# Expert rows added in memory by serial accumulating scatters instead of written to two places

## The chip, the cores and the metric

One Trainium2 chip, one of its cores. The metric is the device time of one execution in microseconds. The median of three runs of the kernel before is 1367.39 us (1364.63 to 1367.42).

## The reference, cut to what matters

Two transformer blocks run one after the other on 512 tokens of width 1024. The change lies at the end of the second block: a mixture of 32 experts of which each token takes two, a residual, and the last norm.

```
for e in range(N_EXPERTS):                       # 32 experts
    hid = silu(tok @ w_gate[e]) * (tok @ w_up[e])      # 1024 -> 256
    out = out + combine[:, e:e+1] * (hid @ w_down[e])  # 256 -> 1024; combine is 0 but for two experts a token
x = x + gate_f * out
return rmsnorm(x, norm_final)
```

So every token's result is its row of `x` plus the rows of two experts.

## The kernel before, in words

The program is written by hand, one instruction list for each engine, with semaphores between them. The first 1100 us (both mixers, the dense feed-forward, the router) are not touched, but for one step: near 30 us ScalarE's queue writes zeros over the buffer `y` in memory (`clear_y`, line 696, four DMAs of 1 MB).

The expert stage runs over the experts b = 0 to 31. Each has one static block of 64 token places; a token's row is held as two halves of 512 numbers, so a block is 128 partitions x 512. Tokens beyond 64 of an expert go to overflow blocks, which a loop with a run-time count (here it runs once) handles at `OVER_AT` = 16.

- **SP** streams the weights, three DMAs of 1 MB an expert, into a ring of seven slots (`expert_weights`, lines 593 to 608). The load for an expert waits until the expert seven places before it has used its slot: gate/up part by `unit_done`, down part by `m_down`. The overflow's weights take one turn of the ring between experts 15 and 16, so expert 31 takes the slot of expert 24, and expert 23 that of 16.
- **POOL** issues for every b a gather of token rows from memory (`gather`, line 1743, three buffers `XG`, two to three experts ahead) and, four experts behind, a scatter of result rows into `y` (`store`, line 1751, `scatter_rows`, line 1747). It does them in the order written in lines 1781 to 1791. Rows of unused places have an index out of bounds and are skipped. At b = 16 it runs `overflow` (line 1758): the first overflow gather, gather 17, stores 12 to 14, an empty scatter that only primes the semaphore `over_y`, then in the loop a gather and a scatter, each after a drain (lines 1772 and 1777). Gather 18 follows after this.
- **TensorE**, for every b: gate and up matmuls (line 2323), transposes of the next expert's rows (line 2311), down matmuls of the expert before (line 2341), a transpose of the hidden row (line 2330).
- **VectorE**, for every b: products of the hidden rows (lines 1517, 1518), shift and scale of the next rows (1510, 1512), the scaling of the result rows of the expert before into `YB`, two buffers (`y_static`, line 1529, and line 1527), and a copy (1523). `y_static(b)` waits on `y_out` until store b - 2 has landed, since that reads the same buffer.

`y` has two parts of 512 rows: a token's first expert writes to row t, its second to row 512 + t (constant `places`, line 2581), so no row is written twice and no scatter waits for another.

The tail. Experts 30 and 31 are not stored: TensorE puts their rows where they belong with selector matmuls straight into PSUM (`place_rows`, line 2399). SP waits for all scatters and reads `y` back, eight DMAs of 512 KB (lines 656 to 661), a chunk of 128 tokens being two of them. VectorE adds both to the residual `X` (`add_rows`, line 1584); TensorE adds `X` to PSUM through an identity matmul (`sum_rows`, line 2404); ScalarE squares and sums (line 991) and takes the root (line 993); VectorE scales (`finish`, line 1593); SP stores the chunk (line 664).

Of the kernel before, what the change touches and what calls it, by code (L numbers as in the profile page):

```python
# [12 lines left out]
F32 = mybir.dt.float32  # L13
# [3 lines left out]
ACT = mybir.ActivationFunctionType  # L17
ALU = mybir.AluOpType
AX = mybir.AxisListType

P = 128
S = 512
D = 1024
NC = S // P
# [18 lines left out]
N_EXP = 32  # L43
# [8 lines left out]
OVER_AT = 16  # L52
# [25 lines left out]
HALF = D // 2  # L78
# [3 lines left out]
def build(nc, t):  # L82

    ctx = ExitStack()
    with ctx:
# [22 lines left out]
        X = sb("x", [P, NC, D])  # L108
        IDN = sb("ident", [P, P])
        COLS = sb("cols", [P, 72])  # L110
# [6 lines left out]
        PS = ctx.enter_context(nc.psum_tensor("ps", [P, 8, 512], F32))  # L117

        def ar(off, n, rows=P):
            return AR[0:rows, off:off + n]  # L120
# [100 lines left out]
        NB, ENDA, ENDB = ar(19456, 32), ar(19488, 64), ar(19552, 64)  # L221
# [6 lines left out]
        YB = ar(16896, 1024).rearrange("p (b n) -> p b n", b=2)  # L228
        SGM, HR = ar(17920, 128), ar(18048, 128)
        HT = ar(18176, 256).rearrange("p (b n) -> p b n", b=2)  # L230
        YC = ar(0, 8192).rearrange("p (c k n) -> p c k n", c=NC, k=2)
        YBO = ar(18432, 512)
        SEL, SELF = [ar(20000, 512), ar(18944, 512)], ar(20512, 2)
        ZERO = EXPF[:, 12288:13312]
        SUM_BANK = (2, 0, 4, 6)
        YW = ar(8192, 4096).rearrange("p (c n) -> p c n", c=NC)
        TMPK = ar(18432, 1024).rearrange("p (b s) -> p b s", b=2)

        loaded = [sem("loaded0"), sem("loaded1")]
# [2 lines left out]
        stored = sem("stored")  # L242
# [198 lines left out]
        fin_x, fin_d = sem("final_x"), sem("final_done")  # L441
# [81 lines left out]
        def _(sp):  # L523
# [133 lines left out]
            sp.wait_ge(y_out[0], 16 * (N_EXP // 2 - 1))  # L657
            sp.wait_ge(y_out[1], 16 * (N_EXP // 2 - 1))
            for c in range(NC):
                for k in range(2):  # L660
                    sp.dma_start(YC[:, c, k, :], t["y"][S * k + P * c:S * k + P * c + P, :]).then_inc(chunk_in[c], 16)
            for c in range(NC):
                sp.wait_ge(fin_d, c + 1)
                sp.dma_start(t["out"][0, P * c:P * c + P, :], X[:, c, :]).then_inc(stored, 16)
# [23 lines left out]
        def _(act):  # L688
# [7 lines left out]
            def clear_y(i):  # L696
                if i == 0:
                    act.wait_ge(xg_zero, 1)
                act.dma_start(t["y"][2 * P * i:2 * P * i + 2 * P, :].rearrange("(p a) n -> p a n", a=2), ZERO.unsqueeze(1).broadcast_to([P, 2, D])).then_inc(stored, 16)

            for n in range(A0, V0):
                split_hi(act, 0, n // 2, n % 2)
# [272 lines left out]
            def gate(b, bank):  # L975

                act.wait_ge(unit_done, b + (M0 + 1))
                act.activation(SGM, PS[:, bank, 0:P], ACT.Sigmoid).then_inc(m_sig, 1)  # L978
# [7 lines left out]
                act.activation(SGM, PS[:, 1, 0:P], ACT.Sigmoid).then_inc(over_step, 1)  # L986
            for b in range(OVER_AT, N_EXP):
                gate(b, b % 2)
            for c in range(NC):
                act.wait_ge(xr_tr, NC + c + 1)  # L990
                act.activation(YW[:, c, :].rearrange("p (h n) -> p h n", h=2), PS[:, SUM_BANK[c]:SUM_BANK[c] + 2, :], ACT.Square, scale=D ** -0.5, accum_out=SS[:, c:c + 1]).then_inc(norm_sq, 1)
                act.wait_ge(norm_sq, NC * 3 + c + 1)
                act.activation(SS[:, 4 + c:5 + c], SS[:, c:c + 1], ACT.Sqrt, bias=COLS[:, 58:59]).then_inc(norm_rs, 1)

        @block.vector
        def _(dve):
# [532 lines left out]
            def y_static(b):  # L1529
                dve.wait_ge(m_down, b + 1)  # L1530
                if b >= 2:
                    dve.wait_ge(y_out[b % 2], 16 * (b // 2))
                y_copy(b, b % 2, WS[:, b:b + 1])
# [47 lines left out]
                elif b == OVER_AT + 2:  # L1581
                    selectors()

            def add_rows(c):
                dve.wait_ge(chunk_in[c], 48)
                link(dve.tensor_tensor(X[:, c, :], X[:, c, :], YC[:, c, 0, :], ALU.add))
                dve.tensor_tensor(X[:, c, :], X[:, c, :], YC[:, c, 1, :], ALU.add).then_inc(fin_x, 1)
            add_rows(0)
            y_static(N_EXP - 1)
            add_rows(1)  # L1590
            add_rows(2)

            def finish(c):
                dve.wait_ge(norm_rs, RS_MIX + 2 * NC + c + 1)
                link(dve.reciprocal(SS[:, 4 + c:5 + c], SS[:, 4 + c:5 + c]))
                dve.scalar_tensor_tensor(X[:, c, :].rearrange("p (h n) -> p h n", h=2), PS[:, SUM_BANK[c]:SUM_BANK[c] + 2, :], SS[:, 4 + c:5 + c],
                                         ROW_F.rearrange("p (h n) -> p h n", h=2), ALU.mult, ALU.mult).then_inc(fin_d, 1)
            finish(0)
            add_rows(3)
            for c in range(1, NC):  # L1600
                finish(c)

        @block.gpsimd
        def _(pool):
# [141 lines left out]

            def scatter_rows(rows, index, signal):
                pool.indirect_dma_start(halves_of_y, bass.IndirectOffsetOnAxis(ap=index, axis=0), rows, None,
                                        bounds_check=4 * S - 1, oob_is_err=False).then_inc(signal, 16)
            pool.wait_ge(xg_zero, 2)  # L1750
            def store(b):
                pool.wait_ge(y_cp, b + 1)
                if b == 0:
                    pool.wait_ge(idx_d, 2)
                    pool.wait_ge(stored, 16 * NC)
                scatter_rows(YB[:, b % 2, :], IDXS[:, b:b + 1], y_out[b % 2])

            def overflow():
                pool.wait_ge(idx_d, 4)
                gather(0, OVER_AT % 3, IDXG[:, 32:33], over_x)  # L1760
                pool.wait_ge(xt_tr, OVER_AT)
                gather(OVER_AT + 1, place(OVER_AT + 1) % 3, IDXG[:, OVER_AT + 1:OVER_AT + 2], xg_in[place(OVER_AT + 1) % 3])
                for b in range(OVER_AT - 4, OVER_AT - 1):
                    store(b)
                scatter_rows(YBO, IDXS[:, 51:52], over_y)
                pool.wait_ge(route_d, 1)
                n = pool.value_load(NRI, min_val=1, max_val=OVER)
                with pool.Fori(0, n) as j:
                    pool.wait_ge(over_step, STEPS * j + (STEPS + 1))
                    pool.tensor_tensor(ENDA[:, 0:8], ENDB[:, 0:8], ENDB[:, 0:8], ALU.add)  # L1770
                    pool.tensor_copy(IDXC[:, 0:1], IDXG[:, bass.ds(j + (N_EXP + 1), 1)])
                    pool.drain()
                    gather(0, OVER_AT % 3, IDXC[:, 0:1], over_x)
                    pool.wait_ge(over_step, STEPS * j + (STEPS + 11))
                    pool.tensor_tensor(ENDA[:, 8:16], ENDB[:, 0:8], ENDB[:, 0:8], ALU.add)
                    pool.tensor_copy(IDXC[:, 1:2], IDXS[:, bass.ds(j + N_EXP, 1)])
                    pool.drain()
                    scatter_rows(YBO, IDXC[:, 1:2], over_y)
                pool.wait_ge(over_x, 16 * n + 16)
                pool.tensor_tensor(ENDA[:, 24:32], ENDB[:, 0:8], ENDB[:, 0:8], ALU.add)  # L1780
            for b in range(N_EXP):
                if b != OVER_AT + 1:
                    if b >= 3:
                        pool.wait_ge(xt_tr, b - 1 if b == OVER_AT else b - 2)
                    gather(b, place(b) % 3, IDXG[:, b:b + 1], xg_in[place(b) % 3])
                if b == OVER_AT:
                    overflow()
                elif 4 <= b and not OVER_AT < b < OVER_AT + 3:
                    store(b - 4)
            for b in range(N_EXP - 4, N_EXP - 2):  # L1790
                store(b)

        @block.tensor
        def _(pe):
# [604 lines left out]
            def place_rows(c, x):  # L2399
                for h in range(2):  # L2400
                    r = slice(BLOCK * h, BLOCK * h + BLOCK)
                    pe.matmul(PS[:, SUM_BANK[c] + h, :], SEL[x][r, P * c:P * c + P], YB[r, x, :], start=x == 0, stop=False)  # L2402

            def sum_rows(c):
                pe.wait_ge(fin_x, c + 1)
                for h in range(2):
                    last = pe.matmul(PS[:, SUM_BANK[c] + h, :], IDN[:, :], X[:, c, HALF * h:HALF * h + HALF], start=False, stop=True)  # L2407
                last.then_inc(xr_tr, 1)
            pe.wait_ge(jb_d, 6)
            pe.wait_ge(y_cp, N_EXP - 1)  # L2410
            for c in range(3):
                place_rows(c, 0)
            pe.wait_ge(y_cp, N_EXP)
            place_rows(0, 1)
            place_rows(1, 1)
            sum_rows(0)
            place_rows(2, 1)
            sum_rows(1)
            place_rows(3, 0)
            place_rows(3, 1)  # L2420
            sum_rows(2)
            sum_rows(3)


POOL_TAPS = 16
# [110 lines left out]
def _constants():  # L2536
# [41 lines left out]
    route[:, 0:P] = np.triu(np.ones((P, P)), 1)  # L2578
    route[:, P:2 * P] = 1
    tok = np.arange(S).reshape(NC, P).T  # L2580
    places = np.stack([np.stack([2 * tok, 2 * (tok + S * k)], -1) for k in range(2)], 2)
    route[:, 256:272] = places.reshape(P, 16) - FAR
    route[:, 272:280] = BLOCK * np.arange(8)
    c["route_consts"] = route
# [36 lines left out]
```

## Time and profile before

| | |
|---|---|
| median of three runs | 1367.39 us |
| the profiled execution | 1367.68 us |
| its span, first to last instruction | 1365.8 us |
| TensorE busy | 1289.8 us (94%) |
| VectorE busy | 653.3 us (48%) |
| ScalarE busy | 381.7 us (28%) |
| POOL busy | 268.7 us (20%) |
| moved by DMA | 253.38 MB |

PE is TensorE, PEld its weight loads, DVE VectorE, ACT ScalarE, POOL GpSimd, SP the engine that issues most DMAs; "SPq" and "POOLq" are the queues on which an engine issues. In a timeline a row gives the start and the length of an instruction (or of several merged, with their count), and in brackets how long the engine had been idle and what ended it. A DMA's landing is counted from its issue. `y<-arena` is a scatter, `arena<-h,arena` a gather, `arena<-y` a read of `y`, `in_w_exp` the expert weights.

### The profile page before, as it was taken

What the parts mean: (1) busy time and instruction counts of PE and PEld (TensorE: products, weight loads), DVE (VectorE), ACT (ScalarE), POOL (GpSimd) and SP (SyncE); (2) the same over time, 40 slices, a digit from 0 to 9 for tenths busy, and PEclk for the clock granted to TensorE, in tenths of its full rate; (3) what the DMA queues carried; (4) which work ended last, traced back from release to release, by engine and by line L of the source; (5) the groups of instructions that cost most, each with busy time, mean ns of one, the idle gap of its engine ahead of it and who ended that gap; (6) DMA issues with size and microseconds to landing.
All of it is one profiled execution on the core that took longest, in us unless ns stands there. A gap on an engine that the chain in (4) does not pass through costs nothing.

```text
span 1365.8 us, 17684 instructions
## 1 busy us (share of the span) xinstructions
PE 1289.8 (94%) x7351; PEld 988.5 (72%) x7351; DVE 653.3 (48%) x792; ACT 381.7 (28%) x499; POOL 268.7 (20%) x254
## 2 busy tenths in 40 slices
PE   6999999999999999999998999999989889979987
PEld 5888878877788888888886788777867745534543
DVE  3322533357467365563666522237763436433335
ACT  4222455453333231221334232223221400000002
POOL 1410000002011030110202000263342023323210
PEclk9999999999999999999999999999999889999999
DMA  6523332442435256253440223224015879999995
GB/s 249 188 93 98 106 136 98 174 175 94 154 123 216 93 189 231 106 222 114 185 164 32 95 97 112 87 73 140 2 58 213 341 291 413 416 416 415 418 385 209
DMA packets 45859, 253.38 MB, mean 186 GB/s; under 512 B 10222, under 2 KB 10878, under 8 KB 19164
## 3 DMA queue, kind: packets, MB, share of 16 engines
q1 hardware_dynamic: 36812, 227.94, 44.1%
q0 software_dynamic: 7024, 17.07, 3.3%
q10 hardware_dynamic: 1952, 7.34, 1.4%
q8 instruction: 54, 0.88, 0.3%
q14 instruction: 17, 0.14, 0.0%
HBM read 240.52 MB, written 20.99 MB: 191 GB/s over the span
## 4 chain that ended last, share of the span: by engine, by line
PE 81%; DMA 6%; DVE 6%; issue 3%; ACT 2%; POOL 1%; SPq 1%; POOLq 0%; DVEq 0%; ACTq 0%
PE ps L353 21%; PE ps L355 21%; PE ps L354 21%; PE ps L2323 6%; DMA experts<-in_w_exp 4%; PE ps L2341 3%; PE ps L2158 1%; DVE experts L1329 1%; PE ps L2311 1%; DMA arena<-h,arena 1%; DVE w_low L338 1%; SPq L605 1%; PE ps L1867 1%; PE ps L2402 1%; PE ps L2407 1%
## 5 line engine op out<-in xcount | busy, mean ns | idle before, releaser
L338 DVE TENSOR_TENSOR w_low<-raw,w_high 128x2048 fp32r<-128x2048 f32 x81 | 214.6, 2649 | 271.5 <-ACT w_high L334 271.5
L353 PE MATMUL ps<-u_high,w_high 128*128 128x512 f32 (+1 forms) x712 | 278.9, 392 | 1.7 <-DVE u_low L321 1.7
L354 PE MATMUL ps<-u_low,w_high 128*128 128x512 f32 (+1 forms) x712 | 277.2, 389 | 0.0
L355 PE MATMUL ps<-u_high,w_low 128*128 128x512 f32 (+1 forms) x712 | 277.2, 389 | 0.0
L334 ACT ACTIVATE w_high<-raw 128x2048 fp32r<-128x2048 f32 x81 | 154.6, 1910 | 167.8 <-PE ps L355 139.0
L353 PEld LDWEIGHTS ps<-u_high,w_high 128*128 128x128 f32 (+1 forms) x712 | 132.9, 187 | 32.3 <-issue 3.8
L355 PEld LDWEIGHTS ps<-u_high,w_low 128*128 128x128 f32 (+1 forms) x712 | 132.9, 187 | 28.8
L354 PEld LDWEIGHTS ps<-u_low,w_high 128*128 128x128 f32 (+1 forms) x712 | 133.0, 187 | 28.4 <-issue 0.2
L353 PE MATMUL ps<-w_high,v_high 128*128 128x512 f32 x320 | 125.3, 392 | 2.8 <-POOL v_low L1708 2.8
L354 PE MATMUL ps<-w_low,v_high 128*128 128x512 f32 x320 | 124.5, 389 | 0.0
L355 PE MATMUL ps<-w_high,v_low 128*128 128x512 f32 x320 | 124.5, 389 | 0.0
L1662 POOL TENSOR_TENSOR v_low<-arena,v_high 128x1024 fp32r<-128x1024 f32 x16 | 54.1, 3384 | 260.5 <-ACT v_high L806 260.5
L2323 PE MATMUL ps<-experts,arena 128*64 128x256 f32 x704 | 82.5, 388 | 9.0 <-DMA experts<-in_w_exp 8.1
L353 PE MATMUL ps<-w_high,u_high 128*128 128x512 f32 (+1 forms) x192 | 73.8, 384 | 9.1 <-ACT w_high L334 5.0
L2323 PEld LDWEIGHTS ps<-experts,arena 128*64 128x64 f32 x704 | 52.2, 139 | 33.1 <-issue 9.1
L355 PE MATMUL ps<-w_high,u_low 128*128 128x512 f32 (+1 forms) x192 | 72.9, 380 | 0.0
L354 PE MATMUL ps<-w_low,u_high 128*128 128x512 f32 (+1 forms) x192 | 72.7, 379 | 0.0
L978 ACT ACTIVATE arena<-ps 128x128 f32<-128x128 f32 x32 | 8.9, 278 | 227.2 <-PE ps L2323 227.2
L353 PEld LDWEIGHTS ps<-w_high,v_high 128*128 128x128 f32 x320 | 60.1, 188 | 15.7 <-issue 3.5
L355 PEld LDWEIGHTS ps<-w_high,v_low 128*128 128x128 f32 x320 | 60.1, 188 | 12.5
L354 PEld LDWEIGHTS ps<-w_low,v_high 128*128 128x128 f32 x320 | 60.1, 188 | 12.3
L1517 DVE TENSOR_TENSOR arena<-arena,ps 128x128 f32<-128x128 f32 x32 | 9.2, 288 | 113.7 <-ACT arena L978 113.7
(401 smaller groups left out, 1726.9 us busy)
## 6 DMA issues: line engine op xcount, KB each, us to landing
raw<-in_w SPq DMA_DIRECT2D x82, 1024.0 KB, 5.0
experts<-in_w_exp SPq DMA_DIRECT2D x69, 1024.0 KB, 23.5
arena<-in_w_exp SPq DMA_DIRECT2D x30, 1024.0 KB, 23.6
arena<-in_w_ada SPq DMA_DIRECT2D x24, 1024.0 KB, 5.0
y<-experts ACTq DMA_DIRECT2D x4, 1024.0 KB, 4.9
gates<-arena POOLq DMA_DIRECT2D x16, 256.0 KB, 2.3
arena<-gates POOLq DMA_DIRECT2D x2, 2048.0 KB, 10.0
arena<-y SPq DMA_DIRECT2D x8, 512.0 KB, 7.5
```

The source lines that it names most:

```text
L334: act.activation(WH[:, 1 - s, :], RAW[:, 1 - s, :], ACT.Copy).then_inc(hi_ready, 1)
L338: dve.tensor_tensor(WL[:, 1 - s, :], RAW[:, 1 - s, :], WH[:, 1 - s, :].bitcast(F32), ALU.subtract).then_inc(lo_ready, 1)
L353: pe.matmul(out, a[0], b[0], start=start, stop=False)
L354: pe.matmul(out, a[0], b[1], start=False, stop=False)
L355: return pe.matmul(out, a[1], b[0], start=False, stop=stop)
L605: sp.dma_start(SLOTS[slot][:, w], e[:, w]).then_inc(gu_in[slot], 16)
L1329: dve.copy_predicated(dst, own, src).then_inc(lvl_a, 1)
L1662: pool.tensor_tensor(VL[:, 2 * s:2 * s + 2, :], SQ[:, s % 2, :, :], VH[:, 2 * s:2 * s + 2, :].bitcast(F32), ALU.subtract).then_inc(hid_lo, 1)
L1867: last = pe.matmul(PS[64 * hh:64 * hh + 64, 4 + pair % 2, P * c:P * c + P], VT[:, kc, 64 * hd:64 * hd + 64], PTB[:, n % 2, x, :], start=(b ...
L2158: last = pe.matmul(out[:, hh, P * c:P * c + P], k_[r, P * c:P * c + P], q_[r, P * c:P * c + P], start=True, stop=True)
L2323: last = pe.matmul(PS[BLOCK * g:BLOCK * g + BLOCK, bank, 0:256], XT[:, x, P * c + BLOCK * h:P * c + BLOCK * h + BLOCK], SLOTS[slot][:, HAL ...
L2341: last = pe.matmul(PS[BLOCK * g:BLOCK * g + BLOCK, 5 + x, :], HT[:, x, BLOCK * k:BLOCK * k + BLOCK], SLOTS[slot][:, w:w + HALF], start=k = ...
```

## The change

`y` shrinks to 512 rows, and both experts of a token go to row t. The scatter adds to what lies there. Since two adds to one row must not overlap, every scatter first waits until the scatter before it has landed: stores by `y_out`, the empty overflow scatter by store 14, and after the loop POOL waits for the last overflow scatter before it goes on to gather 18. Zeroing takes four DMAs of 512 KB.

In the tail four reads of 512 KB take the place of eight. POOL adds each chunk to `X`, behind its last store; VectorE adds `X` to the PSUM sums in place, and the identity matmuls are gone. TensorE places the rows of experts 30 and 31 chunk by chunk. ScalarE takes one dummy root after the last expert, so that the table for Sqrt is loaded by then.

```diff
-        YC = ar(0, 8192).rearrange("p (c k n) -> p c k n", c=NC, k=2)
+        YC = ar(0, 4096).rearrange("p (c n) -> p c n", c=NC)
...
             for c in range(NC):
-                for k in range(2):
-                    sp.dma_start(YC[:, c, k, :], t["y"][S * k + P * c:S * k + P * c + P, :]).then_inc(chunk_in[c], 16)
+                sp.dma_start(YC[:, c, :], t["y"][P * c:P * c + P, :]).then_inc(chunk_in[c], 16)
...
-                act.dma_start(t["y"][2 * P * i:2 * P * i + 2 * P, :].rearrange("(p a) n -> p a n", a=2), ZERO.unsqueeze(1).broadcast_to([P, 2, D])).then_inc(stored, 16)
+                act.dma_start(t["y"][P * i:P * i + P, :], ZERO).then_inc(stored, 16)
...
+            act.activation(COLS[:, 55:56], COLS[:, 59:60], ACT.Sqrt)
             for c in range(NC):
-                act.wait_ge(xr_tr, NC + c + 1)
+                act.wait_ge(fin_x, c + 1)
...
-            def add_rows(c):
-                dve.wait_ge(chunk_in[c], 48)
-                link(dve.tensor_tensor(X[:, c, :], X[:, c, :], YC[:, c, 0, :], ALU.add))
-                dve.tensor_tensor(X[:, c, :], X[:, c, :], YC[:, c, 1, :], ALU.add).then_inc(fin_x, 1)
-            add_rows(0)
-            y_static(N_EXP - 1)
-            add_rows(1)
-            add_rows(2)
+            def summed(c):
+                bank = PS[:, SUM_BANK[c]:SUM_BANK[c] + 2, :]
+                dve.wait_ge(chunk_in[c], 33)
+                dve.wait_ge(xr_tr, NC + c + 1)
+                dve.tensor_tensor(bank, bank, X[:, c, :].rearrange("p (h n) -> p h n", h=2), ALU.add).then_inc(fin_x, 1)
...
-            finish(0)
-            add_rows(3)
+            y_static(N_EXP - 1)
+            summed(0)
             for c in range(1, NC):
-                finish(c)
+                summed(c)
+                finish(c - 1)
+            finish(NC - 1)
...
-                                        bounds_check=4 * S - 1, oob_is_err=False).then_inc(signal, 16)
+                                        bounds_check=2 * S - 1, oob_is_err=False, compute_op=ALU.add).then_inc(signal, 16)
...
                     pool.wait_ge(stored, 16 * NC)
+                else:
+                    pool.wait_ge(y_out[(b - 1) % 2], 16 * ((b - 1) // 2 + 1))
                 scatter_rows(YB[:, b % 2, :], IDXS[:, b:b + 1], y_out[b % 2])
...
+                pool.wait_ge(y_out[(OVER_AT - 2) % 2], 16 * ((OVER_AT - 2) // 2 + 1))
                 scatter_rows(YBO, IDXS[:, 51:52], over_y)
...
                 pool.tensor_tensor(ENDA[:, 24:32], ENDB[:, 0:8], ENDB[:, 0:8], ALU.add)
+                pool.wait_ge(over_y, 16 * n + 16)
+                pool.tensor_tensor(ENDA[:, 16:24], ENDB[:, 0:8], ENDB[:, 0:8], ALU.add)
...
+            for c in range(NC):
+                pool.wait_ge(chunk_in[c], 32)
+                pool.tensor_tensor(X[:, c, :], X[:, c, :], YC[:, c, :], ALU.add).then_inc(chunk_in[c], 1)
...
-            for c in range(3):
+            place_rows(0, 0)
+            pe.wait_ge(y_cp, N_EXP)
+            place_rows(0, 1).then_inc(xr_tr, 1)
+            for c in range(1, NC):
                 place_rows(c, 0)
-            pe.wait_ge(y_cp, N_EXP)
-            place_rows(0, 1)
-            place_rows(1, 1)
-            sum_rows(0)
-            place_rows(2, 1)
-            sum_rows(1)
-            place_rows(3, 0)
-            place_rows(3, 1)
-            sum_rows(2)
-            sum_rows(3)
+                place_rows(c, 1).then_inc(xr_tr, 1)
...
-    places = np.stack([np.stack([2 * tok, 2 * (tok + S * k)], -1) for k in range(2)], 2)
+    places = np.stack([np.stack([2 * tok, 2 * tok], -1) for k in range(2)], 2)
...
-    aps["y"] = nc.dram_tensor("y", [2 * S, D], F32, kind="Internal").ap()
+    aps["y"] = nc.dram_tensor("y", [S, D], F32, kind="Internal").ap()
```

## Rows read from the trace of the kernel before

**Rows 1.** busy time by stretches: us, engines' busy us (instructions), PEclk, DMA share, GB/s
```profile
25.00:35.00 10.00, 10.00 (x46) 8.29 (x45) 2.98 (x2) 2.83 (x2) 0.00 (x0) 1.00 0.58 210
...
1095.00:1105.00 10.00, 5.88 (x64) 4.38 (x62) 2.36 (x7) 0.00 (x0) 4.21 (x4) 0.50 0.22 48
...
1205.00:1215.00 10.00, 5.21 (x25) 2.67 (x23) 2.93 (x6) 0.00 (x0) 2.31 (x4) 0.66 1.02 421
...
1325.00:1335.00 10.00, 8.13 (x54) 4.10 (x50) 4.82 (x10) 0.28 (x1) 0.98 (x1) 1.00 0.57 235
```

**Rows 2.** chain of waits from 1200 us: start us, us, what
```profile
1199.59 7.40 DMA y<-arena
...
1227.84 7.07 DMA arena<-h,arena
...
1306.65 29.32 DMA experts<-in_w_exp
```

**Rows 3.** timeline, cycles of experts 18 and 19: start us, us, engine, line
```profile
1239.31 3.67 PE L2323 MATMUL ps<-experts,arena 128*64 128x256 f32 x32
...
1245.63 3.67 PE L2323 MATMUL ps<-experts,arena 128*64 128x256 f32 x32
...
1251.81 0.75 DVE L1527 SCALAR_TENSOR_TENSOR arena<-ps,arena 128x512 f32<-128x512 f32 x1 [0.21 <-PE ps L2341]
...
1253.36 1.00 POOL L1748 DMA_INDIRECT y<-arena  x1 [3.59 <-DVE arena L1527]
```

**Rows 4.** stores to `y` (line 1748), all 32: from issue to landing
```profile
DMA to landing us min/median/max: 6.3/6.7/7.6
```

**Rows 5.** gathers (line 1744): landing of all 34, then of the first at 1097
```profile
DMA to landing us min/median/max: 2.7/7.3/9.0
...
DMA to landing us min/median/max: 2.9/2.9/2.9
```

**Rows 6.** timeline of POOL: store 0, empty overflow scatter, overflow gather and scatter, gather 18
```profile
1117.95 1.02 POOL L1748 DMA_INDIRECT y<-arena  x1 [7.75 <-DVE arena L1527]
...
1209.88 0.98 POOL L1748 DMA_INDIRECT y<-arena  x1 [0.30 <-issue]
...
1217.79 1.07 POOL L1744 DMA_INDIRECT arena<-h,arena  x1 [6.57 <-issue]
...
1226.35 1.01 POOL L1748 DMA_INDIRECT y<-arena  x1 [4.33 <-issue]
...
1227.84 1.06 POOL L1744 DMA_INDIRECT arena<-h,arena  x1 [0.16 <-issue]
```

**Rows 7.** SP's load of expert 21's last part; landing, 1216:1222; software queue, 1095:1340
```profile
1227.83 0.33 SPq L608 DMA_DIRECT2D arena<-in_w_exp  x1
...
arena<-in_w_exp SPq DMA_DIRECT2D x3, 1024.0 KB, 30.3
...
q0 software_dynamic: 5280, 8.13, 9.2%
```

**Rows 8.** the tail: timeline, and landing of the first and the fourth read of `y`
```profile
1336.11 3.67 PE L2323 MATMUL ps<-experts,arena 128*64 128x256 f32 x32 [1.63 <-DMA experts<-in_w_exp]
...
1339.09 3.73 SPq L661 DMA_DIRECT2D arena<-y  x8
...
1355.90 3.88 PE L2407 MATMUL ps<-x,ident 128*128 128x512 f32 x8
...
1361.49 1.28 DVE L1596 SCALAR_TENSOR_TENSOR x<-ps,sumsq,arena 128x1024 f32<-128x1024 f32 x1
...
DMA to landing us min/median/max: 3.5/3.5/3.5
...
DMA to landing us min/median/max: 6.1/6.7/7.2
```

**Rows 9.** POOL's instructions by line and form: count, busy us, mean ns, idle before
```profile
L1662 POOL TENSOR_TENSOR v_low<-arena,v_high 128x1024 fp32r<-128x1024 f32 x16 | 54.1, 3384 | 260.5 <-ACT v_high L806 260.5
...
L1727 POOL TENSOR_TENSOR x<-x,arena 128x512 f32<-128x512 f32 x4 | 5.2, 1296 | 3.2 <-DVE arena L1354 3.1
```

More of the change, by code:

```diff
@@ L235, in build @@
         SUM_BANK = (2, 0, 4, 6)
-        YW = ar(8192, 4096).rearrange("p (c n) -> p c n", c=NC)
+        YW = ar(4096, 4096).rearrange("p (c n) -> p c n", c=NC)
         TMPK = ar(18432, 1024).rearrange("p (b s) -> p b s", b=2)
@@ L2401, in place_rows @@
                     r = slice(BLOCK * h, BLOCK * h + BLOCK)
[L2402 to L2408, printed above, removed]
+                    last = pe.matmul(PS[:, SUM_BANK[c] + h, :], SEL[x][r, P * c:P * c + P], YB[r, x, :], start=x == 0, stop=x == 1)
+                return last
             pe.wait_ge(jb_d, 6)
             pe.wait_ge(y_cp, N_EXP - 1)
-            for c in range(3):
+            place_rows(0, 0)
+            pe.wait_ge(y_cp, N_EXP)
+            place_rows(0, 1).then_inc(xr_tr, 1)
+            for c in range(1, NC):
                 place_rows(c, 0)
-            pe.wait_ge(y_cp, N_EXP)
-            place_rows(0, 1)
-            place_rows(1, 1)
-            sum_rows(0)
-            place_rows(2, 1)
-            sum_rows(1)
-            place_rows(3, 0)
-            place_rows(3, 1)
-            sum_rows(2)
-            sum_rows(3)
+                place_rows(c, 1).then_inc(xr_tr, 1)
 POOL_TAPS = 16
```

## The prediction

> **What bounds the kernel now.** I read the busy table by stretches first, then the chain of waits, then one cycle of the expert loop, then the stores on POOL. The change touches only the expert stage, from about 1097 us, and the zeroing of `y` near 30 us.
>
> The stretches show the 16 DMA engines nearly idle at 1095 to 1105 and full from then on until about 1325, while TensorE is fully busy at first and later is not [rows 1]. So the stage is a stream of expert weights, loaded into a ring of seven slots, with TensorE a few experts behind it. One expert costs TensorE 6.32 us where nothing stalls: that is the distance of two gate/up groups [rows 3]. At the end the chain of waits runs through a weight load that is issued at 1306.65 and lands 29.3 us later, and the last expert's gate/up begins at 1336.11, when that is in [rows 2, 8].
>
> One stall is not the stream's. At expert 16 (the overflow block) the chain goes through a scatter that takes 7.40 us to land, and then through the gather of expert 18 [rows 2]. POOL does these in program order [rows 6]. The DMA engines stay full through this stall [rows 1], so it costs nothing at the end today: TensorE has used up its lead and catches up with the weights only later.
>
> **Part 1: every scatter waits for the one before it.** Today a store waits only for its rows. Store 0 goes out at 1117.95 [rows 6], the others behind TensorE's cycle, store 12 at 1199.59 [rows 2]. A store takes 6.3 / 6.7 / 7.6 us to land (least, median, most) [rows 4], and POOL takes 0.8 us from the end of what releases it to the issue (1252.56 to 1253.36) [rows 3]. So a serial store costs 7.1 to 8.4 us, against a cycle of 6.32. The accumulating form is not in the trace. It writes memory as a scatter does and reads it as a gather does, whose median is 7.3 [rows 5]; a landing of 7.0 lies between these two rows, and I take it: 7.8 us a step. For the range I keep 7.1 and 8.4, and beyond that a read and a write one after the other (rival 3). No gain can come from here, as the wait is added and nothing of the store is removed.
>
> Landing depends on load: the first gather, before the weights, landed in 2.9 us [rows 5]. The Trainium skill (DMA: Bandwidth & Descriptors, Anatomy of one DMA) fits a GpSimd DMA as 2.0 us plus its bytes over 436 GB/s. By that an estimate for 256 KB is 2.6 us, a step of 3.4 us, and Part 1 would cost nothing; the trace agrees only with its idle gather, not with its 32 stores [rows 4].
>
> Who waits behind a late store: on POOL the next gather; on VectorE the scaling of the expert two later (it reuses that store's buffer), with the copies and products of the following expert behind it; so TensorE too. A step above 6.32 therefore first eats the one to two cycles of slack and then sets TensorE's pace.
>
> From store 0 (1117.95) to the empty overflow scatter there are now 15 serial steps: 15 x 7.8 = 117.0, so it goes out at 1234.95 instead of 1209.88, **25.1 us late** [rows 6]. Then, as before, POOL drains that scatter, gathers the overflow rows, drains, and scatters them (1217.79 to 1226.35 is 8.56). New is the wait for that scatter to land before gather 18: 7.8 in place of the 1.49 from 1226.35 to 1227.84, **6.3 more**. Gather 18 lands in 7.07 as before [rows 2]. Expert 18's gate/up thus begins 31.2 us later, at 1270.5 instead of 1239.3 [rows 3].
>
> **What of this is given back.** Today the 13 cycles from expert 18 to expert 31 take 96.8 us (1239.31 to 1336.11), as they wait for weights [rows 2, 3, 8]. After 31 us of delay the ring is full when they begin. The weights issued at 1217 us need 30 us, so the queue holds work until about 1247, and the next load was released by expert 15's down product at 1227.83 [rows 7]; in the new order that comes some 22 us later, so the stream starves for a few us only. The last weights are asked for when expert 24 frees its slot. So: four cycles at 6.32 while the store chain is still ahead, five at 7.8, and four at 6.32 after the weights have landed and stores land fast again: 25.3 + 39.0 + 25.3 = 89.6. Expert 31 begins at 1360.1, **24.0 us later**.
>
> The adds also read `y`. The software queue moved 8.13 MB and held the engines 9.2% of 245 us [rows 7]; about half is stores, so a second pass of them adds at most 11.3 us to the stream and at least 0. That would put the last weights near 1347; TensorE comes there at 1360, so I take 0. It matters only if Part 1 does not bind (rival 2).
>
> **Part 2: the tail.** Let G be the start of expert 31 (1336.11); the last scaling ends at 1362.77, G + 26.7 [rows 8]. Removed: four of eight 512 KB reads, eight VectorE adds, and the matmuls that brought their sums into PSUM. The first read lands 3.5 us after its issue at 1339.09, G + 6.5; the fourth at G + 11.5 (issued 1340.4, 7.2 us) [rows 8]. POOL then adds 128x1024, four times. Its add into the same tile over 128x512 takes 1.30 us, so 2.6 for one; the nearest 128x1024 form takes 3.38 [rows 9]. At 2.6 the four adds end at G + 17.3. VectorE, which adds each into PSUM (1.28 us, as its scaling of 128x1024 out of PSUM today [rows 8]) and scales the chunk before in between, reaches the last chunk at G + 17.8 anyway. From the last sum in PSUM (the end of the last matmuls, 1359.78) to the end of the last scaling it was 2.99 us [rows 8], so G + 22.1: **4.6 us sooner**. At 3.38 it is 2.0 sooner; a POOL add of 4.5 us would cancel the gain. The load of the Sqrt table moves from ScalarE's first chunk to its wait for the last expert; it is part of this gain and costs nothing there, as ScalarE is idle.
>
> **Part 3: zeroing half as much** near 30 us: TensorE is busy 10.00 of 10 us there, with the DMA engines at 0.58 [rows 1], so less transfer has nothing to shorten: 0. The added TensorE order in the tail (the place matmuls chunk by chunk) ends before POOL's adds do, so 0 too.
>
> **Sum.** +24.0 - 4.6 = +19.4. The profiled execution took 1367.68 us with a span of 1365.8; the median of the runs is 1367.39. So 1367.4 + 19.4 = 1387. With steps of 7.1: 14.6 + 5.6 = 20.2 late at expert 18, then 13 x 6.32 = 82.2, so +5.6 at expert 31 and +1.0 in all, 1368. With 8.4: 34.1 + 6.9 = 41.0 late, then about 96.7, +40.9 and +36 in all, 1404.
>
> **Rivals.**
> 1. *The chain is hidden, faster.* If an accumulating store landed in under 5.5 us, a step would fit in 6.32 and only the tail would count: -4.6, **1363**. For it: the idle gather's 2.9 us. Against: no store in the loaded stage landed under 6.3 [rows 4]. It decides at 5.5 us. It is also where the fit of the Trainium skill named in Part 1 leads. 10%.
> 2. *The stream becomes longer.* Landings stay near 6.3, TensorE catches up at 6.32, and the added reads set the end: up to +11.3 - 4.6, between **1363 and 1374**, likeliest 1370. For it: the engines are full [rows 1]. 12%.
> 3. *Read and write in series.* Landing about 10 us (7.0 and the idle 2.9) while the stream is full, a step of 10.8. By 1250 only 12 steps are done; then the stream starves and landing falls to twice the idle 2.9. The empty scatter would go out near 1268, expert 18 start near 1292 (+53), and 13 cycles of about 7.3 put expert 31 at 1387: +51 - 4.6, **1413**. For it: the Trainium skill (Collectives: The Full Stack, The bandwidth ceiling) has an adding transfer at half the rate of a copy, as it has two source reads; no run here shows it. 16%.
>
> **How the numbers follow.** The forecast has 62%, with 1368 to 1404 as its own range. Slower by over 0.2% (2.7 us, about what a measurement of this kernel can tell from no change) are the forecast, rival 3 and most of rival 2: 0.86. Rival 1 is faster, 0.10; 0.04 is left for no change. The range 1368 to 1410 leaves out rival 1, the low end of rival 2 and the upper half of rival 3, together 0.2.
>
> **What would show it.** Right: scatters spaced evenly at 7 to 8.5 us from 1118 on, POOL's idle time before them ended by a DMA, VectorE's scaling waiting for `y`; expert 18 some 30 us later; no waits for weights after it; a tail from expert 31 of about 22 us instead of 27. Wrong: stores spaced at 6.3 with no DMA wait (rival 1), weight waits as before but later (rival 2), store landings of 10 us (rival 3), or POOL adds far above 2.6 us.

## The result: 1411 us, slower by 3.3%

The changed kernel takes 1411.22 us (median of four runs, 1410.15 to 1413.13), the kernel before, run beside it, 1366.49. The ratio is 1.0331, with an interval of 1.0313 to 1.0349. The forecast was 1387 with a range up to 1410: the sign is right, the size is not, by 24 us. The profiled execution took 1411.25 us, with a span of 1409.4 in place of 1365.8, so 43.6 us are to be found.

The page of the changed kernel first: the chain that ended last by engine, and the two groups around the stores (busy us, mean ns | idle time before, what ended most of it).

```profile
PE 70%; DMA 17%; DVE 7%; issue 3%; POOL 2%; ACT 1%; POOLq 0%; SPq 0%; DVEq 0%; ACTq 0%
...
L1747 POOL DMA_INDIRECT y<-arena x32 | 51.2, 1601 | 181.0 <-DVE arena L1527 130.7
...
L1527 DVE SCALAR_TENSOR_TENSOR arena<-ps,arena 128x512 f32<-128x512 f32 x32 | 24.0, 751 | 106.2 <-DMA y<-arena 100.1
```

VectorE's scaling, which fills a store's buffer, now waits 100 us in all for stores that have not landed. The stores themselves, from issue to landing, answer to [rows 4]:

```profile
DMA to landing us min/median/max: 2.7/8.4/10.3
```

The chain of waits from 1126 us on (start us, us, what), at three places:

```profile
1126.61 8.27 DMA y<-arena
1134.93 0.04 issue
1134.97 0.76 DVE arena L1527
1135.79 8.41 DMA y<-arena
...
1239.99 8.26 DMA y<-arena
...
1249.06 3.69 DMA y<-arena
...
1267.87 10.15 DMA y<-arena
1278.06 0.04 issue
1278.11 0.03 POOLq L1747
1278.13 0.52 issue
1278.65 0.03 POOLq L1743
1278.68 0.18 issue
1278.87 9.94 DMA y<-arena
```

Store after store stands in it: landing, some 0.8 us, next issue. Between 1134.97 and 1135.79 the view names a scaling of VectorE, and the page puts 130.7 us of POOL's idle time down to it. That is a coincidence in time. Store 2, which goes out at 1135.79, had its rows at 1129.15, when the third scaling ended (the row at 1128.40 in the timeline below); the scaling at 1134.97 is the fourth, of the expert after, and waits for the same landing because it reuses store 1's buffer. At 1278.06 to 1278.87 no scaling stands there, and the 0.81 us are POOL's own way from the landing to the issue. So one step is landing plus 0.8 to 0.9 us.

The stretches (us, then busy us and instructions of PE, PEld, DVE, ACT and POOL, PEclk, DMA share, GB/s) answer to [rows 1]:

```profile
1205.00:1215.00 10.00, 9.87 (x62) 4.53 (x60) 2.82 (x6) 0.28 (x1) 2.63 (x2) 0.86 1.02 410
...
1245.00:1255.00 10.00, 7.28 (x39) 3.22 (x35) 0.87 (x3) 0.28 (x1) 3.07 (x4) 0.81 0.45 150
1255.00:1265.00 10.00, 7.96 (x61) 4.39 (x63) 3.57 (x7) 0.28 (x1) 3.92 (x9) 1.00 0.12 17
1265.00:1275.00 10.00, 4.14 (x28) 2.24 (x26) 1.50 (x4) 0.28 (x1) 4.79 (x4) 0.71 1.01 400
```

The weight stream, which in the kernel before does not pause here, stops from about 1247 to 1265 because no slot of the ring comes free: SP issues no load between 1236.23 and 1263.21, when expert 15's down product has freed one. The stores that land there take 2.7 to 3.7 us instead of 8 to 10. Where the stream is full, they are long again.

The timeline (start us, us, engine, line) gives the milestones that answer to [rows 3, 6, 8]:

```profile
1117.34 1.65 POOL L1747 DMA_INDIRECT y<-arena  x1 [7.76 <-DVE arena L1527]
...
1128.40 0.75 DVE L1527 SCALAR_TENSOR_TENSOR arena<-ps,arena 128x512 f32<-128x512 f32 x1 [0.21 <-PE ps L2348]
...
1236.23 0.91 SPq L605 DMA_DIRECT2D arena<-in_w_exp  x2
...
1253.50 1.56 POOL L1747 DMA_INDIRECT y<-arena  x1 [2.87 <-DMA y<-arena]
...
1257.58 1.11 POOL L1743 DMA_INDIRECT arena<-h,arena  x1 [2.15 <-issue]
...
1260.61 1.61 POOL L1747 DMA_INDIRECT y<-arena  x1 [1.56 <-issue]
...
1263.21 0.33 SPq L608 DMA_DIRECT2D arena<-in_w_exp  x1
...
1265.13 1.08 POOL L1743 DMA_INDIRECT arena<-h,arena  x1 [0.57 <-issue]
...
1277.12 3.67 PE L2330 MATMUL ps<-experts,arena 128*64 128x256 f32 x32
...
1303.39 3.67 PE L2330 MATMUL ps<-experts,arena 128*64 128x256 f32 x32
...
1355.13 3.67 PE L2330 MATMUL ps<-arena 128*64 128x256 f32 x32
...
1381.25 3.67 PE L2330 MATMUL ps<-experts,arena 128*64 128x256 f32 x32
...
1384.93 1.54 POOL L1747 DMA_INDIRECT y<-arena  x1 [4.25 <-issue]
...
1389.09 1.75 SPq L660 DMA_DIRECT2D arena<-y  x4
...
1392.39 9.27 POOL L1798 TENSOR_TENSOR x<-x,arena 128x1024 f32<-128x1024 f32 x4 [5.92 <-DMA arena<-y]
...
1405.07 1.28 DVE L1593 SCALAR_TENSOR_TENSOR x<-ps,sumsq,arena 128x1024 f32<-128x1024 f32 x1
```

Set against the kernel before, in the order of the forecast:

| milestone | before | after | later by | forecast |
|---|---|---|---|---|
| empty overflow scatter (after 15 stores) | 1209.88 | 1253.50 | 43.6 | 25.1 |
| gate/up of expert 18 | 1239.31 | 1277.12 | 37.8 | 31.2 |
| gate/up of expert 31 (G) | 1336.11 | 1381.25 | 45.1 | 24.0 |
| end of the last scaling | 1362.77 | 1406.35 | 43.6 | 19.4 |

The last row accounts for the whole difference of the spans.

### The profile page after: what moved, and what is told of

It is laid out like the page before. It is cut to its first block, busy times and chain, and to the rows that moved or that the text cites. A ratio compares the mean times of both kernels' runs of the same rounds, so it can differ in the third digit from the quotient of the medians.

```text
span 1409.4 us, 17683 instructions
## 1 busy us (share of the span) xinstructions
PE 1297.4 (92%) x7335; PEld 986.7 (70%) x7335; DVE 648.4 (46%) x788; ACT 381.9 (27%) x500; POOL 297.9 (21%) x259
## 4 chain that ended last, share of the span: by engine, by line
PE 70%; DMA 17%; DVE 7%; issue 3%; POOL 2%; ACT 1%; POOLq 0%; SPq 0%; DVEq 0%; ACTq 0%
PE ps L353 20%; PE ps L355 20%; PE ps L354 20%; DMA y<-arena 16%; PE ps L2165 1%; PE ps L2330 1%; DVE experts L1329 1%; DVE arena L1527 1%; DVE w_low L338 1%; PE ps L1874 1%; PE ps L2071 0%; DMA ident<-in_ident 0%; PE ps L1861 0%; PE ps L2094 0%; PE ps L2270 0%
## 5 line engine op out<-in xcount | busy, mean ns | idle before, releaser
L1747 POOL DMA_INDIRECT y<-arena x32 | 51.2, 1601 | 181.0 <-DVE arena L1527 130.7
L1527 DVE SCALAR_TENSOR_TENSOR arena<-ps,arena 128x512 f32<-128x512 f32 x32 | 24.0, 751 | 106.2 <-DMA y<-arena 100.1
L2330 PEld LDWEIGHTS ps<-experts,arena 128*64 128x64 f32 x704 | 49.2, 139 | 30.1 <-DVE arena L1553 4.2
## 6 DMA issues: line engine op xcount, KB each, us to landing
arena<-in_w_exp SPq DMA_DIRECT2D x30, 1024.0 KB, 13.4
```

What stands on the lines that cost most here:

```text
L1527: dve.scalar_tensor_tensor(YB[:, y, :], PS[:, 5 + y, :], weight, GH, ALU.mult, ALU.mult).then_inc(y_cp, 1)
L2330: last = pe.matmul(PS[BLOCK * g:BLOCK * g + BLOCK, bank, 0:256], XT[:, x, P * c + BLOCK * h:P * c + BLOCK * h + BLOCK], SLOTS[slot][:, HAL ...
```

## The experiments

Each was timed beside the kernel before; the kernels are called by their numbers here.

**1. The waits alone.** Plain scatters into two parts of `y` and the old tail; only the three waits are added.

```
 def store(b):
     pool.wait_ge(y_cp, b + 1)
...
+    else:
+        pool.wait_ge(y_out[(b - 1) % 2], 16 * ((b - 1) // 2 + 1))
     scatter_rows(YB[:, b % 2, :], IDXS[:, b:b + 1], y_out[b % 2])
...
+pool.wait_ge(y_out[(OVER_AT - 2) % 2], 16 * ((OVER_AT - 2) // 2 + 1))
 scatter_rows(YBO, IDXS[:, 51:52], over_y)
...
+pool.wait_ge(over_y, 16 * n + 16)
```

> The kernel before with the three added waits alone: plain scatters into two parts of y, each waiting for the one before. Theory (a serial chain of store landings sets the pace; a plain store takes 6.7 us to land under the weight stream, and 0.9 us pass from landing to issue): steps of 7.6 us, so the empty overflow scatter goes out near 1232 us, expert 18 starts some 28 us late, and the time is 1380 to 1395. Rival (the adding itself is the cost, the waits are hidden by TensorE's cycle): within 5 us of the kernel before.

Measured: 1387.29 us (1381.73 to 1389.38) against 1365.85, ratio 1.0145 (1.0119 to 1.017). Its stores, from issue to landing:

```profile
DMA to landing us min/median/max: 2.3/6.6/8.5
```

Three rows of its timeline (store 0, the empty overflow scatter, expert 31):

```profile
1116.06 1.02 POOL L1748 DMA_INDIRECT y<-arena  x1 [7.76 <-DVE arena L1527]
...
1229.23 0.98 POOL L1748 DMA_INDIRECT y<-arena  x1 [6.29 <-DMA y<-arena]
...
1355.53 3.67 PE L2328 MATMUL ps<-experts,arena 128*64 128x256 f32 x32
```

Plain stores land as they did before (6.6 us), the 15 steps take 113.2 us, 7.5 each, and expert 31 begins 19.4 us later. Expert 18 begins 24.2 us later (1263.47), less than the 28 that were expected. Serial order alone thus makes the kernel slower, by 21.4 us, with the step that the forecast's working gives for a plain store. What is missing to 1411 is not in the waits alone.

**2. The adding alone.** The accumulating form into two parts of `y`, no wait added, the old tail.

```
-    bounds_check=4 * S - 1, oob_is_err=False).then_inc(signal, 16)
+    bounds_check=4 * S - 1, oob_is_err=False, compute_op=ALU.add).then_inc(signal, 16)
```

> The kernel before with accumulating scatters alone: two parts of y, no row added twice, no wait added. Theory (chain): stores land in about 8.4 us but nothing queues behind them, stores stay at TensorE's 6.3 us; only the second pass over y costs DMA time, so 1366 to 1380. Rival (the adding itself loads the DMA engines so much that the weight stream sets a later end): 1395 or more.

Measured: 1380.75 us (1379.56 to 1382.12), ratio 1.0106 (1.0089 to 1.0122). It lies 0.8 us above what the theory gave, and far from the rival's 1395. Its stores, from issue to landing:

```profile
DMA to landing us min/median/max: 4.1/8.8/11.3
```

Its software queue from 1095 to 1350 us, in the view of the DMA queues (packets, MB, share of 16 engines):

```profile
q0 software_dynamic: 7184, 8.00, 13.4%
```

The same row of kernel 6 below, whose stores are plain:

```profile
q0 software_dynamic: 5280, 8.13, 8.9%
```

For nearly the same bytes the queue holds the engines 34.2 us in place of 22.7 (13.4% and 8.9% of 255): 11.5 us more on each engine. As long as TensorE does not wait, the stores still go out 6.32 us apart, since nothing waits for them, but the weights that share these engines come later: expert 31 begins at 1348.33, 12.2 us after [rows 8], and still waits for a weight load.

```profile
1348.33 3.67 PE L2323 MATMUL ps<-experts,arena 128*64 128x256 f32 x32 [0.64 <-DMA experts<-in_w_exp]
```

The Trainium skill (Collectives: The Full Stack, The bandwidth ceiling) has the adding step of a collective at half the rate of a copying one; the trace agrees for engine time, if about half of the 22.7 us was stores, as the prediction took it, for then their half doubled. The landing did not double: 8.8 us instead of 6.7.

**3 and 4. Both kernels with light weights.** From expert 7 on only an eighth of each expert's weights is loaded, and the rest of the slot keeps those of an earlier expert; the amount of arithmetic and all stores stay. If the full weight stream makes the stores long, the chain should vanish here.

```
-w = slice(UNIT * part, UNIT * part + UNIT)
+w = slice(UNIT * part, UNIT * part + 256)
...
-sp.dma_start(SLOTS[slot][:, 2 * UNIT:], e[:, 2 * UNIT:]).then_inc(dn_in[slot], 16)
+sp.dma_start(SLOTS[slot][:, 2 * UNIT:2 * UNIT + 256], e[:, 2 * UNIT:2 * UNIT + 256]).then_inc(dn_in[slot], 16)
```

> The changed kernel with one eighth of the weights loaded for experts 7 to 31 (256 of 2048 columns of each part; the rest of a slot keeps the weights of an earlier expert, so the result is not the reference's). Theory (landings are long because the weight stream fills the DMA engines): stores land in about 4 us, a step of 5 us fits into 6.3 us, the chain vanishes, and this kernel is 2 to 7 us faster than e4_before_light. Rival (the adding form itself lands in 8 us or more whatever the load): 20 us or more slower than e4_before_light.

> The kernel before with the same one eighth of the weights for experts 7 to 31 (result not the reference's), the partner of e3_after_light. Both theories: TensorE's cycle of 6.3 us paces the experts, no waits for weights; 1340 to 1355 us, since the 14.6 us of weight waits between experts 18 and 31 go.

Measured: the changed kernel 1343.12 us (1342.53 to 1343.95), the kernel before 1347.08 (1346.23 to 1347.67). The stores of the changed kernel (3), from issue to landing:

```profile
DMA to landing us min/median/max: 2.7/3.8/7.9
```

Those of the kernel before (4):

```profile
DMA to landing us min/median/max: 2.1/2.5/6.0
```

With lightly loaded DMA engines the same change is 4.0 us **faster**: a step of 3.8 + 0.9 fits in TensorE's 6.32, expert 31 begins within 1 us in both (1314.61 and 1313.66), and only the tail counts. This is rival 1, and its condition, a landing under 5.5 us, is met only with light weights. So the loss needs the weight stream.

**5. The conflicting experts set apart.** The waits are there because two experts may add to the same token's row. A token's two experts lie in one group of eight. Here the groups are interleaved (place b holds expert 8 * (b % 4) + b // 4), so that stores to the same row are four or more apart; the reuse of the store buffers orders them already. The wait for the store before goes; the accumulating form, the waits around the overflow block and the new tail stay.

```
-link(dve.scalar_tensor_tensor(KIDX[:, cs, :], RS[:, 10, cs].unsqueeze(2).broadcast_to([P, 2, 2]), 8.0, KIDX[:, cs, :], ALU.mult, ALU.add))
+link(dve.scalar_tensor_tensor(KIDX[:, cs, :], KIDX[:, cs, :], 4.0, RS[:, 10, cs].unsqueeze(2).broadcast_to([P, 2, 2]), ALU.mult, ALU.add))
...
-else:
-    pool.wait_ge(y_out[(b - 1) % 2], 16 * ((b - 1) // 2 + 1))
...
+pool.wait_ge(y_out[(OVER_AT - 3) % 2], 16 * ((OVER_AT - 3) // 2 + 1))
...
-for e in range(N_EXP):
+for b in range(N_EXP):
+    e = PER_GROUP * (b % N_GROUP) + b // N_GROUP
```

> The changed kernel with the experts in another order: a token's two experts are always of one group of eight, so the groups are interleaved (place b holds expert 8*(b mod 4) + b//4) and two stores that can meet in a row lie at least four apart. The wait of a store for the one before goes; the reuse of the two result buffers already keeps stores four apart in order. The waits around the overflow stay. Theory (chain plus adding): stores back at TensorE's 6.3 us, the adding's load on the weight stream stays (expert 31 at 1348 to 1356 as in e2_add_only), the short tail stays: 1367 to 1380. Rival (the chain is a symptom; the adds' load on the DMA engines and the waits at the overflow make the time): 1395 or more.

Measured: 1374.16 us (1373.27 to 1375.54), ratio to the kernel before 1.0056 (1.0039 to 1.0073). Its timeline:

```profile
1118.01 1.65 POOL L1747 DMA_INDIRECT y<-arena  x1 [7.75 <-DVE arena L1527]
1124.37 1.59 POOL L1747 DMA_INDIRECT y<-arena  x1 [3.34 <-DVE arena L1527]
...
1348.77 3.67 PE L2329 MATMUL ps<-experts,arena 128*64 128x256 f32 x32 [1.71 <-DMA experts<-in_w_exp]
```

The stores are as long as in the changed kernel (median 8.7 us), but go out 6.32 apart again, and expert 31 waits for weights as before. 37.1 of the 44.7 us are gone with this wait and the new order; the order by itself, with the wait kept, was not run. With the waits that stay around the overflow block, expert 18 begins 13.5 us later than in kernel 2 (1258.16 and 1244.62), and yet expert 31 only 0.4 us later: a single delay is given back while TensorE catches up with the weights. What is left, 8.5 us, is near 14.9 - 4.7 = 10.2: the adding (kernel 2) less the tail (kernel 6).

**6. The tail alone.** Plain scatters, no added waits, two parts of `y`; only the first part is read and added, in the new way. The rows of each token's second expert are left out of the sum.

```
-for k in range(2):
-    sp.dma_start(YC[:, c, k, :], t["y"][S * k + P * c:S * k + P * c + P, :]).then_inc(chunk_in[c], 16)
+sp.dma_start(YC[:, c, :], t["y"][P * c:P * c + P, :]).then_inc(chunk_in[c], 16)
...
+for c in range(NC):
+    pool.wait_ge(chunk_in[c], 32)
+    pool.tensor_tensor(X[:, c, :], X[:, c, :], YC[:, c, :], ALU.add).then_inc(chunk_in[c], 1)
```

> The kernel before with the changed tail alone: plain scatters into two parts of y, nothing waits; the tail reads back, adds and sums the first part only (the rows of a token's second expert are left out of the result). It prices the tail: by the forecast 4.6 us sooner, by the changed kernel's trace (17.3 instead of 23.7 us from the first read) 4 to 7 us sooner, so 1359 to 1362. Rival (POOL's adds and the reads cost as much as they save): 1364 to 1367.

Measured: 1360.95 us (1360.2 to 1362.12), ratio 0.9966 (0.9953 to 0.9978): 4.7 us faster. The timeline of its tail:

```profile
1333.83 3.67 PE L2325 MATMUL ps<-experts,arena 128*64 128x256 f32 x32 [1.63 <-DMA experts<-in_w_exp]
...
1336.88 1.75 SPq L660 DMA_DIRECT2D arena<-y  x4
...
1354.00 1.28 DVE L1593 SCALAR_TENSOR_TENSOR x<-ps,sumsq,arena 128x1024 f32<-128x1024 f32 x1
```

With G at 1333.83 the reads go out at G + 3.05, as before [rows 8], and the last scaling ends at G + 21.4 in place of G + 26.7; the forecast had G + 22.1.

**7. Gather 18 ahead of the overflow wait.** In the changed kernel the wait for the last overflow scatter is moved from ahead of gather 18 to ahead of store 15, which asks whether that wait is a cost of its own.

```
-pool.wait_ge(over_y, 16 * n + 16)
...
 def store(b):
...
+    if b == OVER_AT - 1:
+        pool.wait_ge(over_y, 16 * over_n[0] + 16)
```

> The changed kernel with the wait for the last overflow scatter moved from before gather 18 to before store 15, so gathers 18 and 19 go out first. Theory (the chain of stores paces everything after it): gather 18 is 5 us earlier, but store 15 only 2 to 3 us, so 1406 to 1411. Rival (that wait costs its 6 us and more, as the forecast's sum has it): 1405 or less.

Measured: 1411.09 us (1409.68 to 1413.67), no change. Its timeline, gather 18 and store 15:

```profile
1263.73 1.09 POOL L1743 DMA_INDIRECT arena<-h,arena  x1 [0.17 <-issue]
...
1268.76 1.63 POOL L1747 DMA_INDIRECT y<-arena  x1 [0.53 <-issue]
```

Expert 18 begins 3.5 us earlier (1273.67), but store 15 goes out 0.9 us later (1268.76, and 1267.87 above) and not 2 to 3 earlier, as was expected; this execution began its stores 1.6 us later. The store chain sets the pace from there on, and an earlier TensorE only waits longer.

**8. The adding alone with light weights.** Kernel 2 with the loads of kernels 3 and 4.

> e2_add_only (adding scatters, no waits, two parts of y) with one eighth of the weights for experts 7 to 31; result not the reference's; partner e4_before_light. Theory (the 15 us of e2_add_only are DMA time taken from the weight stream, seen because the stream sets the end): without the full stream 0 to 4 us slower than e4_before_light, the last store's longer landing. Rival (POOL's longer issue or the longer landings themselves cost it): 8 us or more slower.

Measured: 1351.12 us (1348.53 to 1354.19), 4.0 us above kernel 4, at the edge of what was expected. Expert 31 begins at 1313.03, no later than there, so the rest lies behind it. In the profiled executions the last scaling ends 5.2 us later than in kernel 4: the reads of `y` go out 0.7 us later (the last store lands in 4.1 us instead of 2.5), VectorE's first add comes another 1.7 us later, and from there TensorE's sums take 2.8 us more. TensorE had been idle for 4.49 us before them, and the granted clock is 0.75 and then 0.56 (1325 to 1330 and 1330 to 1335 us), so partly at the lower of its two levels (1.2 and 2.4 GHz), where kernel 4 has 1.00. That last part is not in kernel 2: there 12.2 us are behind at expert 31, the reads of `y` add 2.2 (G + 5.2 instead of G + 3.0, as the last store lands later), and from the reads on it takes 23.7 us, as before.

## Why the prediction was wrong, step by step

**What bounds the kernel, and Part 1's mechanism, held.** Serial stores became TensorE's pace. The prediction named two ways, VectorE's buffer and the next gather on POOL. VectorE's scaling waited for stores 21 times, but what TensorE itself waited for was mostly the gather, which POOL issues only after the store that waits; no wait for weights is left (waiting engine, awaited work: us in total, times, longest):

```profile
DVE arena L1527 <- DMA y<-arena: 100.1, 21, 7.6
...
PE ps L2318 <- DMA arena<-h,arena: 40.6, 17, 5.9
```

**The step that failed is the size of a store: "a landing of 7.0 lies between these two rows, and I take it: 7.8 us a step".** The accumulating form does not lie between the plain scatter (6.7) and the gather (7.3). It landed in 8.4 us here (the median of all 32, nine of which went out after the stream had stopped or ended and took 2.7 to 4.7), and in 8.7 to 8.8 where the next store does not wait for it (kernels 5 and 2), so being serial is not what makes it long. From store 0 to the last store ahead of the overflow block it is 131.7 us in 14 steps (1117.34 to 1249.06), 9.4 each in place of 7.8; the fifteenth, with the stream stopped, took 4.4. Kernel 1 shows what the forecast had priced: plain stores in series, 7.5 a step, 1387.29 us. The upper end of the range, 8.4 a step, was too low as well, since it was taken from plain stores.

**"6.3 more" at the overflow block did not come.** From the empty scatter to gather 18 it is 11.6 us in place of 17.96 (1209.88 to 1227.84, [rows 6]): TensorE was done with the overflow rows by then (1253.7), and with the stream stopped the scatters landed fast. That "the stream starves for a few us only" was wrong too: the load that went out at 1227.83 goes out at 1263.21, 35 us later and not 22, and the DMA engines stand at 0.12 from 1255 to 1265. So the lateness fell from 43.6 to 37.8. Kernel 7 shows that a wait there has no price of its own while the chain follows.

**"What of this is given back", 89.6 us, failed with the same term.** The 13 cycles took 104.1 us (1277.12 to 1381.25). The weights were in time, and the shape is that of the forecast: the first four cycles took 26.3 us (25.3 forecast), the last four 26.1 (25.3). The five between took 51.7 in place of 39.0, 10.3 each, because the chain went on with steps of 9.4 to 11.2 us as soon as the stream was full again. That is 14.5 us of the miss; before the overflow block it is 43.6 - 25.1 = 18.5, and the overflow block gave 12.1 back (6.3 forecast, -5.8 measured). 18.5 - 12.1 + 14.5 = 20.9, against 45.1 - 24.0 = 21.1 measured at expert 31; the 0.2 are in the forecast's own 31.2, where 25.1 + 6.3 is 31.4. The forecast's working with 9.4 us a step would have given about 1421 (+57.0 at expert 18, +57.8 at expert 31), so its other terms were not all right either: behind the stop of the stream, which it had too short, 45.1 was left of the 57.8, and the tail then gained 3.0 less than forecast.

**"The adds also read `y`", taken as 0, held for the stream of the changed kernel.** The bound of 11.3 us was nearly right: kernel 2 shows 11.5 of engine time, and 12.2 at expert 31 where no chain covers it. In the changed kernel the chain is longer than the stream, and it does not show at the end. The engine time and the longer landing may be one thing, which no run here separates; the prediction had priced only the first.

**Part 2 was right alone and lost in company.** Kernel 6 gave 4.7 us for a forecast of 4.6; the POOL adds took 9.27 / 4 = 2.32 us each (2.6 forecast). In the changed kernel it is G + 25.1 instead of G + 26.7, so 1.6. From the issue of the reads to the end of the last scaling it is 17.3 us in place of 23.7, which is the gain, but the reads go out at G + 7.8 instead of G + 3.0: TensorE ran ahead of the chain at the end, and store 29, for which the reads wait, goes out at 1384.93, G + 3.7. The prediction measured the tail from G and took the last stores to be as far along as before.

**The rivals.** Rival 1 needs lightly loaded DMA engines (kernels 3 and 4). Rival 2 is the course of kernels 2 and 5, at 1381 and 1374, where stores are not serial, but with landings of 8.7 to 8.8 us and not near 6.3. Rival 3 came nearest in time, 1413. Parts of its course are there, the empty stream around 1255 and landings of about 10 us behind 1267, but the median landing was 8.4 and not 10, and the stores with the stream stopped took 3.7 at most and not twice 2.9.

**The parts do not add up to the whole.** Waits 21.4, adding 14.9, tail -4.7: 31.6 us against 44.7. The rest, as we read it, is their product: the adding lengthens every store, and the waits put every store on the path. From store 0 to the empty scatter the changed kernel takes 136.2 us, kernel 1 113.2; no kernel with waits and adding but without the new tail was run.

With the full weights no kernel here that adds in memory beats the one before; the best, kernel 5, stays 8.5 us behind. The tail's gain needs a single row set to read, and so the adding or something else that makes one; no version with the gain and the full result without the adding was tried.

## What to carry to other kernels

A transfer that is hidden today is priced at its landing the day something waits for it, and its landing is that of the loaded queue with its own form: measure an accumulating scatter beside the stream that it will run beside, rather than from the plain one. Where serial order is only there because neighbours may touch the same row, an order of the work that sets conflicting rows a few buffers apart removes the chain (37 us here, kernel 5) without removing the adds. A tail is counted from the last thing that it waits for, not from the last expert of the engine that happened to be ahead of it.

## What the runs showed of the hardware

- An accumulating indirect store of 128 rows lands in 3.8 us beside light loads (kernels 3 and 8) and in 8.4 to 8.8 beside full ones; the plain one in 2.5 (kernel 4) and 6.7. The Trainium skill (DMA: Bandwidth & Descriptors, Anatomy of one DMA) gives by its fit an estimate of 2.6 us; the plain store beside light loads agrees, the three others do not.
- POOL is held 1.60 us by the issue of an accumulating store and 1.01 by that of a plain one.
- The queue moves 7184 packets for it in place of 5280, with nearly the same bytes (8.00 and 8.13 MB, kernels 2 and 6), and holds the engines 11.5 us longer; gathers in the same queue land in 8.3 to 8.7 us instead of 7.2 to 7.3.
